# Order of the modulation rows, the sums of squares and the norm in the opening of a diffusion trunk

**Trace summary.** How to read it: one execution, slowest core, us unless ns; L and a number is a source line. 1 busy time by engine, 2 the same in 40 slices (tenths; PEclk the granted TensorE clock), 3 DMA queues, 4 the chain that set the end, 5 groups by cost and what they waited for, 6 DMA issues and landing times.

```text
span 3406.2 us, 49718 instructions
## 1 busy us (share of the span) xinstructions
PE 3200.3 (94%) x18760; PEld 2716.6 (80%) x18760; DVE 1512.8 (44%) x2047; ACT 1241.8 (36%) x1777; POOL 397.4 (12%) x304
## 2 busy tenths in 40 slices
PE   6999999999999989999999988998999899899998
PEld 5788888899888878788888867887788787678886
DVE  5555524454436533422222255554455456443334
ACT  3344432444434432221211234444355444432222
POOL 0011100111102201000100100111011112010001
PEclk9999999999999999999999988999999999899999
DMA  4222132111242243123232332222222242322222
GB/s 187 75 70 73 68 124 76 63 62 60 76 150 66 67 139 128 55 91 119 68 122 88 123 124 85 76 73 82 89 76 73 73 133 81 118 80 99 93 98 99
DMA packets 100921, 315.17 MB, mean 93 GB/s; under 512 B 11088, under 2 KB 21456, under 8 KB 100816
## 3 DMA queue, kind: packets, MB, share of 16 engines
q1 hardware_dynamic: 55872, 202.40, 18.0%
q10 hardware_dynamic: 44944, 111.32, 9.7%
HBM read 283.79 MB, written 29.88 MB: 92 GB/s over the span
## 4 chain that ended last, share of the span: by engine, by line
PE 52%; DVE 4%; issue 3%; ACT 2%; POOL 0%; DMA 0%; ACTq 0%; DVEq 0%; POOLq 0%
PE ps L1443 49%; PE ps L1531 1%; PE ps L1558 1%; DVE wl L921 1%; ACT wh L441 0%; POOL ptl L1425 0%; DVE tmp L931 0%; DVE hl L1096 0%; PE ps L1572 0%; DVE tmp L1087 0%; DMA xz<-xspill 0%; PE ps L1467 0%; ACT prob L492 0%; ACTq L674 0%; PE ps L1501 0%
## 5 line engine op out<-in xcount | busy, mean ns | idle before, releaser
L1443 PE MATMUL ps<-hh,wh 128*128 128x512 f32 x2768 | 831.7, 361 | 35.3 <-DVE wl L921 15.5
L1443 PE MATMUL ps<-hh,wl 128*128 128x512 f32 x2768 | 814.0, 354 | 0.0
L1443 PE MATMUL ps<-hl,wh 128*128 128x512 f32 x2768 | 813.5, 354 | 0.0
L921 DVE TENSOR_TENSOR wl<-raw,wh 128x1024 fp32r<-128x1024 f32 x364 | 489.0, 1344 | 515.3 <-ACT wh L441 486.4
L1443 PEld LDWEIGHTS ps<-hh,wh 128*128 128x128 f32 x2768 | 452.8, 190 | 119.0 <-issue 34.3
L1443 PEld LDWEIGHTS ps<-hh,wl 128*128 128x128 f32 x2768 | 451.8, 190 | 76.4
L1443 PEld LDWEIGHTS ps<-hl,wh 128*128 128x128 f32 x2768 | 452.5, 190 | 74.3 <-issue 0.7
L441 ACT ACTIVATE wh<-raw 128x1024 fp32r<-128x1024 f32 x364 | 383.2, 1054 | 216.5 <-PE ps L1443 181.5
L1443 PE MATMUL ps<-yh,wh 128*128 128x512 f32 (+1 forms) x1296 | 408.8, 370 | 33.5 <-DVE wl L921 20.0
L1443 PE MATMUL ps<-yl,wh 128*128 128x512 f32 (+1 forms) x1296 | 396.1, 360 | 0.0
L1443 PE MATMUL ps<-yh,wl 128*128 128x512 f32 (+1 forms) x1296 | 395.7, 360 | 0.0
(11 more groups left out here) (192 smaller groups left out, 3407.5 us busy)
## 6 DMA issues: line engine op xcount, KB each, us to landing
raw<-in_stream SPq DMA_DIRECT2D x364, 512.0 KB, 3.5
prob<-in_wmod ACTq DMA_DIRECT2D x40, 512.0 KB, 3.5
mraw<-in_wmod ACTq DMA_DIRECT2D x36, 512.0 KB, 3.5
gspill<-prob ACTq DMA_DIRECT2D x32, 384.0 KB, 2.3
tmp<-gspill ACTq DMA_DIRECT2D x24, 384.0 KB, 3.2
early_y<-in_wmod SPq DMA_DIRECT2D x12, 512.0 KB, 14.2
vraw<-gspill ACTq DMA_DIRECT2D x16, 384.0 KB, 3.9
dec<-in_dec ACTq DMA_DIRECT2D x8, 768.0 KB, 4.2
```

The source lines that it names most:

```text
L921: dve.tensor_tensor(wl[:, s, :], raw[:, s, :], wh[:, s, :].bitcast(F32), ALU.subtract).then_inc(sem("w_lo"), 1)
L1443: ins = pe.matmul(out, lhs[w], rhs[x](cols), start=start and n == 0, stop=stop and n == 2)
```

**Starting point.**

| | us |
|---|---|
| median of 3 runs (lowest to highest) | 3413.54 (3406.63 to 3417.59) |
| the profiled execution's own time | 3408.35 |
| its span in the trace | 3406.2 |
| TensorE busy in the span | 3200.3 (94%) |
| VectorE busy in the span | 1512.8 (44%) |
| ScalarE busy in the span | 1241.8 (36%) |
| first scaled product (`L1087`) starts | 29.32 |
| first `pair_tile` matmul (`L1443`) starts | 34.74 |
| last `pair_tile` of the opening starts | 60.53 |

**Computes.**

```python
mod = (silu(c) @ w_mod[l] + b_mod[l]).reshape(B, 1, N_MOD, D)      # modc the same, from c_ctx
h = modulate(rms_norm(x, g_mix[l]), mod[:, :, 0], mod[:, :, 1])    # latent tokens
hc = modulate(rms_norm(xc, g_mix[l]), modc[:, :, 0], modc[:, :, 1])  # context tokens
...                                                               # all mixers read h @ w_in
def modulate(x, shift, scale): return x * (1 + scale) + shift
def rms_norm(x, g): return x * rsqrt(mean(x * x, -1) + eps) * g
```

**Modification.** It touches only the phase `start`. The first two tiles' modulation rows are multiplied ahead of the sums of squares, and ScalarE copies them out around its split of the first weight chunk. In the loop, the row of tile t+2 is issued ahead of the product of tile t-1, and the fold of tile t+1 behind it. VectorE makes the low part of tile t-1 behind the modulation and the scaled product of tile t instead of ahead of them. The first two weight chunks are loaded behind the modulation weights of the second tile, and TensorE waits for them just ahead of the first product.

```diff
--- before.py
+++ after.py
@@ -414,9 +414,10 @@
         def _(sp):
             for t in range(KT):
                 sp.dma_start(xz[:, t, :], a["xT"][t * P:(t + 1) * P, :]).then_inc(sem(f"x_first{t}"), 16)
-            for s in range(2):
-                sp.dma_start(raw[:, s, :], a["stream"][s]).then_inc(sem(f"raw_in{s}"), 16)
             for t in range(KT):
+                if t == 2:
+                    for s in range(2):
+                        sp.dma_start(raw[:, s, :], a["stream"][s]).then_inc(sem(f"raw_in{s}"), 16)
                 for s in range(2):
                     sp.dma_start(early(t, s), a["wmod"][s * KT + t]).then_inc(sem(f"early{t}"), 16)
             with sp.Fori(1, NCHUNK // 2) as i:
@@ -652,17 +653,23 @@
                             act.wait_ge(sem("sq_add"), at.v("sq_add", t - 2))
                         act.activation(tmp[:, t % 2, 0:nt] if t else prob[:, 3, 0:nt], xz[:, t, 0:nt],
                                        ACT.Square).then_inc(sem("sq"), 1)
+
+                    def row_out(t):
+                        cols = slice(t % 2 * 2 * P, (t % 2 + 1) * 2 * P)
+                        act.wait_ge(sem("m_prod"), at.v("m_prod", t + 1))
+                        if t >= 2:
+                            act.wait_ge(sem("m_fold"), at.v("m_fold", t - 1))
+                        act.activation(prob_f[:, cols], ps[:, 6 * BANK:6 * BANK + 2 * P],
+                                       ACT.Copy).then_inc(sem("m_row"), 1)
+
+                    row_out(0)
                     split(at, 0)
+                    row_out(1)
                     root(at, 1, rt[:, 0:nt // P], pair(AUX)[:, 0:nt // P])
-                    for t in range(KT + 1):
-                        if t >= 1:
-                            norm_hi(at, t - 1, layer, 0, nt)
-                        if t < KT:
-                            act.wait_ge(sem("m_prod"), at.v("m_prod", t + 1))
-                            if t >= 2:
-                                act.wait_ge(sem("m_fold"), at.v("m_fold", t - 1))
-                            act.activation(prob_f[:, t % 2 * 2 * P:(t % 2 + 1) * 2 * P],
-                                           ps[:, 6 * BANK:6 * BANK + 2 * P], ACT.Copy).then_inc(sem("m_row"), 1)
+                    for t in range(KT):
+                        norm_hi(at, t, layer, 0, nt)
+                        if t + 2 < KT:
+                            row_out(t + 2)
 
                 elif kind == "summed":
                     root(at, 1, rt[:, 0:nt // P], pair(AUX)[:, 0:nt // P])
@@ -1120,8 +1127,6 @@
                     split(at, 0)
                     spread(at, nt)
                     for t in range(KT + 1):
-                        if t >= 1:
-                            norm_lo(at, t - 1, layer, 0, nt)
                         if t < KT:
                             dve.wait_ge(sem("m_fold"), at.v("m_fold", t + 1))
                             dve.tensor_tensor(by_tile(mods[:, 0, 0:EARLY, :], t),
@@ -1135,6 +1140,8 @@
                                 op0=ALU.add, op1=ALU.mult).then_inc(sem("mod"), 1)
                             dve.wait_ge(sem("mod"), at.v("mod", t + 1))
                             norm_scale(at, t, 0, nt)
+                        if t >= 1:
+                            norm_lo(at, t - 1, layer, 0, nt)
 
                 elif kind == "mods":
 
@@ -1651,32 +1658,43 @@
                 kind, layer, at = ph["kind"], ph["layer"], At(ph)
                 nt, turns = ph.get("nt"), ph["turns"]
                 if kind == "start":
+                    def row(t):
+                        pe.wait_ge(sem(f"early{t}"), 32)
+                        if t:
+                            pe.wait_ge(sem("m_row"), at.v("m_row", t))
+                        for s in range(2):
+                            for kt in range(KT):
+                                ins = strip(6 * BANK + s * P, kt, early(t, s)[:, whole(kt)])
+                        ins.then_inc(sem("m_prod"), 1)
+
+                    def fold(t):
+                        pe.wait_ge(sem("m_row"), at.v("m_row", t + 1))
+                        if t:
+                            pe.wait_ge(sem("m_add"), at.v("m_add", t))
+                        for s in range(2):
+                            r0, c0 = (t % 2 * 2 + s) * P, 7 * BANK + 2 * s
+                            ins = pe.matmul(ps[:, c0:c0 + 2], prob_f[:, r0:r0 + P], sel[:, :], start=True, stop=True)
+                        ins.then_inc(sem("m_fold"), 1)
+
+                    row(0)
+                    row(1)
                     pe.wait_ge(sem("sq_add"), at.v("sq_add", KT - 1))
                     for j in range(nt // P):
                         ins = pe.matmul(pair(AUX)[:, j:j + 1], prob[:, 3, j * P:(j + 1) * P], ones[:, 0:1], start=True,
                                         stop=True)
                     ins.then_inc(sem("sq_used"), 1)
+                    fold(0)
                     spread(at, nt)
-                    pe.wait_ge(sem("w_lo"), at.v("chunk", 2))
-                    for t in range(KT + 2):
-                        if t < KT:
-                            pe.wait_ge(sem(f"early{t}"), 32)
-                            if t:
-                                pe.wait_ge(sem("m_row"), at.v("m_row", t))
-                            for s in range(2):
-                                for kt in range(KT):
-                                    ins = strip(6 * BANK + s * P, kt, early(t, s)[:, whole(kt)])
-                            ins.then_inc(sem("m_prod"), 1)
-                        if t >= 2:
-                            pair_tile(at, t - 2, nt)
-                        if t < KT:
-                            pe.wait_ge(sem("m_row"), at.v("m_row", t + 1))
-                            pe.wait_ge(sem("m_add"), at.v("m_add", t))
-                            for s in range(2):
-                                r0 = (t % 2 * 2 + s) * P
-                                ins = pe.matmul(ps[:, 7 * BANK + 2 * s:7 * BANK + 2 * s + 2], prob_f[:, r0:r0 + P],
-                                                sel[:, :], start=True, stop=True)
-                            ins.then_inc(sem("m_fold"), 1)
+                    for t in range(KT):
+                        if t + 2 < KT:
+                            row(t + 2)
+                        if t == 1:
+                            pe.wait_ge(sem("w_lo"), at.v("chunk", 2))
+                        if t >= 1:
+                            pair_tile(at, t - 1, nt)
+                        if t + 1 < KT:
+                            fold(t + 1)
+                    pair_tile(at, KT - 1, nt)
 
                 elif kind == "summed":
                     for n, (x, name) in enumerate(((prob[:, 3, :], "o_acc"), (tmp[:, 1, :], "o_sq"))):
```

**After the run.** The kernel needs nearly the same time, 0.31% more.

The changed kernel takes 3424.74 us as the median of 10 runs (3417.55 to 3431.32), the kernel before 3414.09 us (3406.63 to 3420.27). The ratio is 1.0031 with a 95% interval of 1.0017 to 1.0044: slower by 6 to 15 us, about 10.6 us.

What follows compares the result with a forecast made beforehand. It took a serial loop of fold, VectorE's turn and product to bound the opening, and TensorE the rest. Loop 8.6, minus earlier start 1.5, plus clock 1, made about 8 us later: 3421 us, range 3413 to 3431.

Steps and rivals of the forecast that it cites:

- nothing behind the opening gives the loss back: Behind the opening: the about 8 us lost are not regained, as TensorE is the bound there.
- a move within 0.3%: Whole kernel: time changes by no more than 0.3% either way; chance 0.66.
- a larger loss: Whole kernel: slower by over 0.3%; chance 0.30.
- The loop: Opening: fold, VectorE's turn and product become serial, 5.5 us a tile; five turns cost about 1.7 us more each, 8.6 us.
- The earlier start: Opening's start: first scaled product earlier, though the broadcast starts some 1.4 us later; net gain about 1.5 us.
- The clock: Opening: TensorE's rise from half clock, at about 37.5 us before, may come a tile later; 1 to 2 us more.
- The way to the other side: Opening: low parts run ahead, the serial loop never closes, TensorE's 3.7 us a tile sets the pace; about 3410 us.

**Why the prediction was right, and which sizes were off.**

**The main cause.** In the words used here, the row is TensorE's product of one tile's modulation weights, the fold turns it into columns, the scaled product and the low part (`hl`) are VectorE's steps for a tile, and the product is TensorE's work on a finished tile. VectorE's low part was put behind the next tile's modulation and scaled product, and these wait for a fold that TensorE issues behind the product that needs the previous low part. That makes one serial circle of fold, modulation, scaled product, low part and product. It showed in the trace of the changed kernel as 5.40 us from one scaled product to the next instead of 3.78, and as 12.7 us in which TensorE waited for low parts instead of 1.7. By the sums further down it cost 9.7 us in that trace; an earlier start (3.3 us) and a lower clock (3.1 us) about cancel, and the opening ended 9.5 us later than before. It was shown from three sides. With the low part put back alone, everything else of the change kept, the kernel took 3409.07 us, 0.9981 of the kernel before (0.9968 to 0.9995). With the low part left in its new place and the fold issued ahead of the product, it took 3401.44 us, 0.9963 (0.9950 to 0.9977). With the low part alone moved in the kernel before, it took 3434.72 us, 1.0048 (1.0031 to 1.0065).

**The forecast as a whole.** It said 3421 us, 8 us more, between 3413 and 3431, by exactly this circle; measured were 3424.74 us and 10.6 us more. It also said that nothing behind the opening gives the loss back, and in the trace 9.5 us at the opening's end became 11.5 us at the end. It gave 0.66 to a move within 0.3% and 0.30 to a larger loss. The ratio of 1.0031 lies on that bound, with an interval on both sides of it.

**The loop.** Predicted were 5.5 us a turn, five turns and 8.6 us lost. The turn measured 5.40 us, 1.62 us more than before, where 1.7 was predicted. Six of the seven intervals between scaled products grew, not five as counted: the second by 0.9 us, the next four by 1.62 each, the last by 3.15, of which 1.5 is clock.

**The earlier start.** Predicted was a net gain of 1.5 us for the first scaled product, from a broadcast 1.4 us later and a row and a fold out of the way. The broadcast came 1.0 us later, the first scaled product 1.7 us earlier. What the forecast left out is the second tile, whose row and fold were also ready early: at the second scaled product the lead was 3.3 us.

**The clock: the step that was mis-sized.** The forecast put 1 to 2 us, 1 us of it in its sum, on a later rise from the half clock at the start. That rise came no later: the granted clock was 1.00 at 36 to 38 us, where the kernel before still had 0.63. The price came somewhere else: in the changed kernel the clock fell again at 59 us, after it had been full since 36 us, and at 66 us, and two products took about 1.5 us longer each, 3.1 us in all; a spell at 90 us, behind the opening, fell where the kernel before ran at full clock.

The three sizes partly cancel, and that the total came out so near is in part luck: the start came out 1.8 us better than forecast, the loop 1.1 us worse (0.9 in the second interval, 1.62 in each of the next five and 0.8 behind the last scaled product make 9.7, by unrounded times), the clock 2.1 us worse. That gives 9.5 us at the opening's end where 8 was forecast; by the next stage's first rotation of positions the lag had grown from 9.5 to 11.1 us: it was still 9.5 us at the product that the spell at 90 us then slowed.

With the longer gaps filled with a repeated row, the clock stayed up there but fell at 43.6 and 50.5 us behind waits of 1.7 us, and the opening ended no earlier (73.76 against 73.47 us). In the traces of the two kernels in which the circle is open, by the low part put back or by the fold ahead of the product, the clock stayed full from 38 us to the opening's end. That the falls follow from the circle's waits is argued from this and was not isolated, and one row speaks against it as the only cause: with the low part put back, the clock fell just behind the opening, where there is no circle (mean 0.61 at 62.5 to 66.5 us, behind a wait of 1.92 us for ScalarE). How much of the 10.6 us the falls make in a mean execution stays open, as each kernel has one trace.

The Trainium skill, "TensorE: Matmul & The Clock Gate", section "A second HAM failure mode: psum-queue depth-cycling", tells of a kernel in which frequent short idles of TensorE between groups of matmuls make its clock swing between the two levels; the trace with the filled gaps agrees, with mean granted clocks of 0.69 and 0.57 in two windows of 4 us of the circle and 1.00 in others. In the changed kernel, however, the clock stayed at 1.00 from 38 to 58 us through three waits of 1.68 us.

**The way to the other side.** It was said that the time would come out near 3410 us, 3.5 us below the kernel before, if the circle didn't close. It did close here. Opened by the low part put back or by the fold issued ahead of the product, the kernel took 3409.07 and 3401.44 us, against 3416.54 us of the kernel before in the same series: the condition was right, and the gain was 2 to 11 us in the first case and 8 to 17 us, more than forecast, in the second, of which the opening explains 4.0.

**What to carry to other kernels.**

When an instruction is moved back on one engine to shorten that engine's loop, follow its result round: does the consumer stand, on its own engine, ahead of what releases the instruction that it was moved behind? If so, two engines that overlapped take turns. A wait of the same length in every turn on one engine, answered by one on the other engine (1.68 us on TensorE and 2.81 us on VectorE here), is the sign in a timeline. The remedy can be on either engine: put the moved instruction back, or issue the release ahead of the consumer; here the second gave the lower median of the two (3401.44 against 3409.07 us), though their intervals overlap.

The Trainium skill, "Perfetto Trace Analysis", section "Optimization Strategy", says that the same gap repeating for a stretch can mean too little buffer space for the next tile. Here the cause was another: with the same buffers, and the order of two steps on TensorE changed, the waits for the low part went from 12.7 to 0.3 us.

**What the runs showed of the hardware that was not expected.**

TensorE's granted clock fell to half behind waits of only 1.7 us that came once in each turn of the circle, and not behind every such wait: at 43.6 and 50.5 us with the filled gaps, and at 48.2 and 55.1 us when the low part alone was moved (means between 0.50 and 0.81 in windows of 4 us from 30 to 58 us). In the changed kernel three waits of 1.68 us passed without a fall, and it fell behind two of 2.68 us, at 59.5 and 66.4 us. In the two kernels with the circle open it stayed at 1.00 from 38 us to the end of the opening; in the kernel before, it did from 38 us on past the opening, with a wait of 1.40 us in it. A product of one tile at half clock took 3.7 us instead of 2.2. Waits alike in length and place ended differently: behind 2.81 us of waiting for the low part of the weights, the clock fell in the changed kernel (product from 89.39 us) and stayed full in the kernel before (from 79.84 us).

The column PEclk can mislead at the start of a trace: with the fold ahead of the product it reads 1.00 from 26 to 36 us, while the product's rows at 34.16 and 34.80 us take 0.84 us each, as they do at half clock, and not 0.51.
